# Seven products instead of eight for part of a feed-forward output matmul

### What does this kernel compute?

```python
def _swiglu(x, w_in, w_out):
    gate, up = jnp.split(x @ w_in, 2, axis=-1)
    return (jax.nn.silu(gate) * up) @ w_out
...
        h = h + 0.5 * _swiglu(_rmsnorm(h, g_ffn1[l]), w_ffn1_in[l], w_ffn1_out[l])
...
        h = h + 0.5 * _swiglu(_rmsnorm(h, g_ffn2[l]), w_ffn2_in[l], w_ffn2_out[l])
    return _rmsnorm(h, g_final)
```

### What does the change do?

In each of the four feed-forward output groups, eight of the 22 pairs of K tiles are multiplied by a form of Strassen's scheme: a 2 x 2 block product (token tiles by K tiles by column blocks) in seven products. The pairs that use it stand every second place (4 to 18 in the first group, 2 to 16 in the second), and the order of the K tiles is changed to suit. Each such pair needs four sums of weight blocks (VectorE `t_add`, rounded by ScalarE `t_high`, corrected by VectorE `t_low`), and four sums of hidden tiles, which are made while the hidden tiles are produced (`lo_corner`, `s_high`, `s_low`). Four of the products collect in the other half of PSUM and are combined with the residual after the last seven. The sums need room, so `h` leaves SBUF: the first block loads `x` again, the second stores `h` to memory and loads it back in halves (`residuals`). The last hidden chunk is turned in SBUF, and in the first block the transposes of the first half of the result move from VectorE to TensorE. Three units of each block go to GpSimd, and some loads (`ws`, `g_v`, `g_fin`) move.

```diff
+    CHUNKS = (3, 4, 5, 6, 7, 0, 1, 2)
+    SEVENS = len(CHUNKS)
+    PLACES = (range(4, 20, 2), range(2, 18, 2))
...
+    turned_out = {f: [UNIT0[f"ffn{f}_out0"] + k for k in (5, 7, 11)] for f in (1, 2)}
...
+            def residuals(f, src, first, last):
+
+                u0, u1 = UNIT0[f"ffn{f}_out0"], UNIT0[f"ffn{f}_out1"]
+                load_even(first, u0 + 20)
+                if f == 2:
+                    sp.wait_ge(h_kept, 16)
+                sp.wait_ge(last_turned, f)
+                sp.dma_start(stage[:, :, :], src[:, :, 0:GW]).then_inc(stage_loaded, 16)
+                free = seven_unit((2 * f - 1) * SEVENS + FROM_H - 1) + 2
+                load_even(u0 + 20, free + 8)
+                sp.wait_ge(unit_used, free)
+                sp.dma_start(h[:, :, GW:D], src[:, :, GW:D]).then_inc(half_back, 16)
+                load_even(free + 8, last)
...
+            def t_high(n):
+
+                act.wait_ge(t_summed, n + 1)
+                nc.scalar.activation(t_hi[:, n % 2, :, :], t_sum[:, n % 2, :, :], ACT.Copy).then_inc(t_rounded, 1)
+
+            def hi_pair(f, c, p):
+
+                u0 = UNIT0[f"ffn{f}_out{c}"]
+                hi_units(u0, 2 * p, 2 * p + 1, BLK if p in PLACES[c] else GW)
+                hi_units(u0, 2 * p + 1, 2 * p + 2)
+                if p + 1 in PLACES[c]:
+                    t_high((2 * (f - 1) + c) * SEVENS + PLACES[c].index(p + 1))
...
+            def t_add(n):
+
+                a = seven_unit(n)
+                b = a + 1
+                dve.wait_ge(raw_loaded[a % RAW], 16 * (a // RAW + 1))
+                dve.wait_ge(raw_loaded[b % RAW], 16 * (b // RAW + 1))
+                if n % (2 * SEVENS) == 0:
+                    dve.wait_ge(unit_used, UNIT0[f"ffn{1 + n // (2 * SEVENS)}_out0"])
+                elif n >= 2:
+                    dve.wait_ge(unit_used, seven_unit(n - 2) + 2)
+                b11, b12 = raw[:, a % RAW, 0:BLK], raw[:, a % RAW, BLK:GW]
+                b21, b22 = raw[:, b % RAW, 0:BLK], raw[:, b % RAW, BLK:GW]
+                t1, t2, t3, t4 = (t_sum[:, n % 2, j, :] for j in (T1, T2, T3, T4))
+                chain(nc.vector.tensor_tensor(t1, b11, b12, ALU.add))
+                nc.vector.tensor_tensor(t3, b12, b22, ALU.add)
+                chain(nc.vector.tensor_tensor(t2, t1, b22, ALU.add))
+                nc.vector.tensor_tensor(t4, t2, b21, ALU.add).then_inc(t_summed, 1)
+
+            def t_low(n):
+
+                dve.wait_ge(t_rounded, n + 1)
+                nc.vector.tensor_tensor(t_lo[:, n % 2, :, :], t_sum[:, n % 2, :, :], t_hi[:, n % 2, :, :].bitcast(F32),
+                                        ALU.subtract).then_inc(t_split, 1)
+
+            def lo_pair(f, c, p, between=None):
+
+                u0 = UNIT0[f"ffn{f}_out{c}"]
+                n = (2 * (f - 1) + c) * SEVENS
+                if p + 1 in PLACES[c]:
+                    t_add(n + PLACES[c].index(p + 1))
+                if p in PLACES[c]:
+                    a = u0 + 2 * p
+                    t_low(n + PLACES[c].index(p))
+                    dve.wait_ge(hi_ready, a + 1)
+                    nc.vector.tensor_tensor(w_lo[:, a % RAW, 0:BLK], raw[:, a % RAW, 0:BLK],
+                                            w_hi[:, a % RING, 0:BLK].bitcast(F32), ALU.subtract).then_inc(lo_ready, 1)
+                else:
+                    lo_units(u0, 2 * p, 2 * p + 1)
+                if between is not None:
+                    between()
+                lo_units(u0, 2 * p + 1, 2 * p + 2)
...
+                def fold():
+
+                    dve.wait_ge(unit_used, done(a))
+                    for t in range(TOK):
+                        nc.vector.scalar_tensor_tensor(out=stage[:, t, :], in0=bank(SET[a], t * GW, GW), scalar=0.5,
+                                                       in1=stage[:, t, :], op0=ALU.mult, op1=ALU.add).then_inc(staged, 1)
...
+            def seven(f, c, p):
...
+                pe.wait_ge(hi_ready, a + 2)
+                high_passes(p1, x11, w11, first)
+                high_passes(c11, x12, w21, False)
+                high_passes(c12, x_s4, w22, False)
+                pe.wait_ge(t_rounded, n + 1)
+                high_passes(q2, x_s2, w_t2, first)
+                high_passes(q3, x_s3, w_t3, first)
+                high_passes(q1, x_s1, w_t1, first)
+                high_passes(c21, x22, w_t4, False)
+                pe.wait_ge(t_split, n + 1)
+                low_pass(q2, x_s2, w_t2, last)
+                low_pass(q3, x_s3, w_t3, last)
+                low_pass(q1, x_s1, w_t1, last)
+                low_pass(c21, x22, w_t4, False)
+                pe.wait_ge(lo_ready, LOW[a])
+                low_pass(p1, x11, w11, last)
+                pe.wait_ge(lo_ready, LOW[a + 1])
+                low_pass(c11, x12, w21, False)
+                low_pass(c12, x_s4, w22, False).then_inc(unit_used, 2)
...
             def ffn_out(f):
                 last = f"ffn{f}_in{FG - 1}"
                 a, b = f"ffn{f}_out0", f"ffn{f}_out1"
+                m = 8 * 2 * (f - 1)
                 pe.wait_ge(taken, TAKEN[last])
-                group(a, hidT_hi, hidT_lo, 0, KF - 4)
+                pairs(f, 0, 0, PLACES[0][0])
+                pe.wait_ge(s_split, 2 * SEVENS * f)
+                pe.wait_ge(staged, STAGED[last] + TOK)
+                pairs(f, 0, PLACES[0][0], KF // 2 - 2)
                 pe.wait_ge(taken, TAKEN[last] + 2)
-                group(a, hidT_hi, hidT_lo, KF - 4, KF)
+                pairs(f, 0, KF // 2 - 2, KF // 2)
+                pe.wait_ge(combined, m + 5)
+                pairs(f, 1, 0, PLACES[1][0])
+                pe.wait_ge(staged, STAGED[a] + TOK)
                 if f == 1:
-                    group(b, hidT_hi, hidT_lo, 0, KF)
+                    pairs(f, 1, PLACES[1][0], KF // 2 - 2)
+                    pe.wait_ge(combined, m + 8 + 5)
+                    turn(from_half(stage, 0), SET[a], HALF)
+                    pairs(f, 1, KF // 2 - 2, KF // 2)
```

More of the change, by code:

```diff
@@ L72, in build, with seven_unit @@
     SET = {name: i % 2 for i, (name, _) in enumerate(groups)}
+    CHUNKS = (3, 4, 5, 6, 7, 0, 1, 2)
+    SEVENS = len(CHUNKS)
+    PLACES = (range(4, 20, 2), range(2, 18, 2))
+    FROM_H = 5
+    PAIRS = []
+    for places in PLACES:
+        seven = iter(4 * i for i in CHUNKS)
+        plain = iter([*(4 * i + 2 for i in range(SEVENS)), *range(4 * SEVENS, KF, 2)])
+        PAIRS.append([next(seven) if p in places else next(plain) for p in range(KF // 2)])
+    K_OUT = [[k + j for k in order for j in range(2)] for order in PAIRS]
+    T1, T2, T3, T4 = range(4)
+    S2, S3, S4 = range(3)
+    def seven_unit(n):
+        c = n // SEVENS % 2
+        return UNIT0[f"ffn{1 + n // (2 * SEVENS)}_out{c}"] + 2 * PLACES[c][n % SEVENS]
     def done(group):
         return UNIT0[group] + UNITS[group]
-    pool_units = [*range(UNIT0["ffn1_in0"] + 7, UNIT0["ffn1_in0"] + 15, 2), *range(UNIT0["mix_out0"] + 5, done("mix_out0"), 2),
+    turned_out = {f: [UNIT0[f"ffn{f}_out0"] + k for k in (5, 7, 11)] for f in (1, 2)}
+    pool_units = [*range(UNIT0["ffn1_in0"] + 7, UNIT0["ffn1_in0"] + 15, 2), *turned_out[1],
+                  *range(UNIT0["mix_out0"] + 5, done("mix_out0"), 2),
                   *range(UNIT0["mix_out1"] + 1, done("mix_out1"), 2), *range(UNIT0["q0"] + 5, UNIT0["q0"] + 13, 2),
-                  *(UNIT0[name] + k for name in ("k1", "v0") for k in (5, 7, 8, 10, 12, 14))]
+                  *(UNIT0[name] + k for name in ("k1", "v0") for k in (5, 7, 8, 10, 12, 14)), *turned_out[2]]
     LOW = {}
@@ L159, in build @@
     big = extra + 8 * KB
+    SLOT = P * 4 * 3
+    s_at = [extra + i * SLOT for i in range(5)] + [big + 2 * KF * KB] + [BASE + i * SLOT for i in range(10)]
+    s_hi = [put(f"s_hi{i}", [P, 3, P], F32R, at=s_at[2 * i]) for i in range(SEVENS)]
+    s_lo = [put(f"s_lo{i}", [P, 3, P], F32R, at=s_at[2 * i + 1]) for i in range(SEVENS)]
+    s_sum = [put(f"s_sum{i}", [P, 3, P], F32, at=s_at[2 * i + 1]) for i in range(SEVENS)]
+    t_hi = put("t_hi", [P, 2, 4, BLK], F32R, at=BASE + 16 * KB)
+    t_lo = put("t_lo", [P, 2, 4, BLK], F32R, at=BASE + 32 * KB)
+    t_sum = put("t_sum", [P, 2, 4, BLK], F32, at=BASE + 32 * KB)
     hidT_hi = put("hidT_hi", [P, KF, SEQ], F32R, at=big)
     hidT_lo = put("hidT_lo", [P, KF, SEQ], F32R, at=big + KF * KB)
+    hid_sum = put("hid_sum", [P, KF, SEQ], F32, at=big + KF * KB)
+    last_hid = put("last_hid", [P, 4, SEQ], F32, at=at_scratch)
     yT_hi = put("yT_hi", [P, KD, SEQ], F32R, at=big)
@@ L227, in build @@
         gfin_loaded = sem("gfin_loaded")
+        t_summed = sem("t_summed")
+        t_rounded = sem("t_rounded")
+        t_split = sem("t_split")
+        corner_copied = sem("corner_copied")
+        s_summed = sem("s_summed")
+        s_rounded = sem("s_rounded")
+        s_split = sem("s_split")
+        last_turned = sem("last_turned")
+        product_copied = sem("product_copied")
+        combined = sem("combined")
+        h_kept = sem("h_kept")
+        stage_loaded = sem("stage_loaded")
```

(190 more changed lines are left out.)

67 lines of the change are left out of this document (43 added, 24 removed).

### What did one profiled run look like?

One profiled execution on the slowest core, in us unless ns is written; L12 is line 12 of the kernel. 1 busy time (PEld: TensorE's weight loads), 2 busy tenths in 40 slices (PEclk: granted clock), 3 DMA queues, 4 the chain that ended last, 5 costly groups with the idle time before them and its releaser, 6 DMA issues.

```text
span 2134.1 us, 23529 instructions
## 1 busy us (share of the span) xinstructions
PE 2123.1 (99%) x9477; PEld 1762.4 (83%) x9477; DVE 1459.8 (68%) x1755; ACT 964.6 (45%) x1090; POOL 89.9 (4%) x42
## 2 busy tenths in 40 slices
PE   9999999999999999999999999999999999999998
PEld 7888888888888888888888888888888888888887
DVE  6776667666474677898888884687776667664544
ACT  6444444444344444444554444445444444443433
POOL 2000000000000000004300220000000000000000
PEclk9999999999999999999999999999999999999999
DMA  7666666665556666755556554566666666655564
GB/s 257 208 195 191 195 192 194 196 193 192 195 189 196 186 201 204 221 183 192 191 190 198 166 177 159 188 206 199 196 192 193 195 190 196 193 194 194 193 193 147
DMA packets 160401, 412.65 MB, mean 193 GB/s; under 512 B 12716, under 2 KB 14628, under 8 KB 160164
## 3 DMA queue, kind: packets, MB, share of 16 engines
q1 hardware_dynamic: 81728, 210.00, 31.7%
q10 hardware_dynamic: 78564, 201.15, 31.0%
HBM read 409.01 MB, written 2.10 MB: 193 GB/s over the span
## 4 chain that ended last, share of the span: by engine, by line
PE 99%; ACT 0%; DMA 0%; DVE 0%; SPq 0%; issue 0%; ACTq 0%; DVEq 0%
PE ps L1196 97%; PE ps L1223 1%; DMA raw<-in_w_ffn_in 0%; PE ps L1364 0%; DVE h L1125 0%; ACT scratch L657 0%; PE ps L1210 0%; SPq L310 0%; DVE ms_part L1140 0%; ACT w_hi L379 0%; DVE xT_lo L710 0%; ACT xT_hi L390 0%; ACT h L679 0%; SPq L295 0%; ACT h L681 0%
## 5 line engine op out<-in xcount | busy, mean ns | idle before, releaser
L702 DVE TENSOR_TENSOR w_lo<-raw,w_hi 128x1024 fp32r<-128x1024 f32 x734 | 908.4, 1246 | 564.9 <-ACT w_hi L379 558.1
L379 ACT ACTIVATE w_hi<-raw 128x1024 fp32r<-128x1024 f32 x767 | 806.0, 1061 | 979.9 <-PE ps L1196 908.5
L1196 PE MATMUL ps<-w_hi,xT_hi 128*128 128x512 f32 x1848 | 494.5, 389 | 0.1
L1196 PE MATMUL ps<-w_hi,xT_lo 128*128 128x512 f32 x1848 | 493.9, 389 | 0.0
L1196 PE MATMUL ps<-w_lo,xT_hi 128*128 128x512 f32 x1848 | 493.9, 389 | 0.0
L1196 PEld LDWEIGHTS ps<-w_hi,xT_lo 128*128 128x128 f32 x1848 | 347.0, 188 | 72.1
L1196 PEld LDWEIGHTS ps<-w_lo,xT_hi 128*128 128x128 f32 x1848 | 347.0, 188 | 71.9
L1196 PEld LDWEIGHTS ps<-w_hi,xT_hi 128*128 128x128 f32 x1848 | 346.7, 188 | 72.2 <-DVE xT_lo L710 0.5
L762 DVE STREAM_TRANSPOSE ps<-stage 32x256 f32<-32x256 f32 (+1 forms) x464 | 241.5, 520 | 8.6
L1196 PE MATMUL ps<-w_hi,hidT_hi 128*128 128x512 f32 x700 | 188.5, 389 | 0.0
L1196 PE MATMUL ps<-w_hi,hidT_lo 128*128 128x512 f32 x700 | 188.5, 389 | 0.0
(11 more groups left out here) (144 smaller groups left out, 909.6 us busy)
## 6 DMA issues: line engine op xcount, KB each, us to landing
raw<-in_w_ffn_in SPq DMA_DIRECT2D x178, 512.0 KB, 4.7
raw<-in_w_ffn_in ACTq DMA_DIRECT2D x173, 512.0 KB, 4.6
raw<-in_w_ffn_out SPq DMA_DIRECT2D x88, 512.0 KB, 4.5
raw<-in_w_ffn_out ACTq DMA_DIRECT2D x88, 512.0 KB, 4.5
raw<-in_w_mix_in SPq DMA_DIRECT2D x40, 512.0 KB, 4.0
raw<-in_w_mix_in ACTq DMA_DIRECT2D x40, 512.0 KB, 4.1
raw<-in_w_mix_out SPq DMA_DIRECT2D x16, 512.0 KB, 4.6
raw<-in_w_mix_out ACTq DMA_DIRECT2D x16, 512.0 KB, 4.5
```

Of the source, the lines that this page charges most:

```text
L379: nc.scalar.activation(w_hi[:, u % RING, :], raw[:, u % RAW, :], ACT.Copy).then_inc(hi_ready, 1)
L702: nc.vector.tensor_tensor(w_lo[:, u % RAW, :], raw[:, u % RAW, :], w_hi[:, u % RING, :].bitcast(F32), ALU.subtract).then_inc(lo_ready, 1)
L1196: ins = nc.tensor.matmul(bank(s, t * GW + b * BLK, BLK), xs[:, k, t * P:(t + 1) * P], ws_[:, (unit0 + k) % (RING if ws_ is w_hi else RAW), ...
```

### How fast was the old version?

| | before |
|---|---|
| time, median of 3 runs | 2136.78 us (2136.11 to 2136.96) |
| span of the profiled execution | 2134.1 us |
| TensorE busy | 2123.1 us (99%), mean granted clock 0.999 |
| VectorE busy | 1459.8 us (68%) |
| ScalarE busy | 964.6 us (45%) |
| GpSimd busy | 89.9 us (4%) |
| transfers | 412.65 MB, 193 GB/s over the span |
| chain that ended last | PE 99%, of it line 1196 (the matmul of `mul_units`) 97% |

### What was predicted before the run?

TensorE was taken to bound the kernel everywhere; 2136.8 - 21.8 (96 matmuls dropped) + 2 (transposes) + 6 (group starts) = 2123 us, range 2116 to 2136.

### Did it help?

Change in run time: +1.9%.

The changed kernel takes 2176.38 us (2175.24 to 2180.07, 4 runs) against 2136.45 us (2136.04 to 2136.96, 4 runs): ratio 1.019, 95% interval 1.0175 to 1.0204. It is 40 us slower, where 2123 us, a faster kernel, was forecast. The profiled execution spans 2174.9 us instead of 2134.1, so 40.8 us are to be found.

What follows compares the result with a forecast made beforehand.

Steps and rivals of the forecast that it cites:

- the ring: Feed-forward output, two pairs: weight load 4.5 us, sums 2.8, correction 1.2, low matmuls 0.9; 9.8 with handovers, against TensorE's 10.2.
- ScalarE issues loads ahead of its roundings: ScalarE's program: loads issued before its roundings (2009.73 against 2010.61 us), the condition for the 9.8 us loop to hold.
- The rival that was named: Output groups: two loads leave at once after each seven, landing 1.4 us later; loop 11.2 us, 2151 us; slower 0.13.
- Two passes in turn into one PSUM bank: TensorE in the output groups: the new matmul order should keep the step of 0.227 us between neighbouring matmuls.
- The 16 transposes: Added work on TensorE: at most 3.6 us, taken as 2 us.
- VectorE fits: Output groups: VectorE needs 9.5 us for a seven and a pair in eight products, within TensorE's 10.2 us.
- The starts of groups: Start of each output group: VectorE runs late from hidden-chunk transposes or folding the finished group; 1.5 us each, 6 us in all.
- The saving: TensorE in the four output groups: 96 matmuls dropped at 0.227 us each, 21.8 us, all on the path.

### Why was the prediction wrong?

**The main cause.** The kernel loads its weights in units, the odd ones issued by ScalarE. The change makes the sums of a seven (a pair of K tiles multiplied in seven products) wait for an odd load, and ScalarE's program issues each odd load only behind its wait for the landing of the odd load before. In a round of two pairs two such loads thus follow each other. In one round of the trace these took 4.9 us and 5.6 us, then the sums 2.8 us: 13.45 us from one rounding of sums to the next (11.9 to 12.7 us on average in the four groups), against the 10.2 us that TensorE needs. VectorE corrects the low parts of the pair at hand only behind these sums, and TensorE waits 40.6 us in all for low parts of weights. With the odd loads issued by SyncE the kernel took 2131.8 us instead of 2176.4. With ScalarE as issuer, but each load issued ahead of the wait for the one before, it took 2132.8 us. Either edit leaves the products, the sums and the residual's transfers as they are, so the serial issue costs about 44 us, waits and what they bring with them.

**The step that failed.** The forecast reckoned a ring, a loop of steps of which each waits for the one before, of 9.8 us (one load of 4.5, the sums 2.8, a correction 1.2, four low matmuls 0.9, handovers) and found that it fits into 10.2. The durations held: loads land in a median of 4.4 us, a sum takes 0.69 us. What was wrong is the path: one load was counted where two stand in series, so that the ring takes 11.9 to 12.7 us on average and does not fit. The waits' after-effects, a lower clock and the restarts of TensorE, had no term at all. The forecast took from one row of before, an issue at 2009.73 ahead of roundings at 2010.61, that ScalarE issues loads ahead of its roundings. It does, but only while the data of the roundings in between has landed. There it had: before, ScalarE's roundings waited for loads of the feed-forward outputs twice, 4.9 us in all. After the change they wait 25 times, 40.8 us in all, since the rounding in between waits for its own load. (With each issue put ahead of that wait these waits stay, 40.3 us, but by then the next load is on its way.) The Trainium skill, page "PSUM — Partial Sum Buffer", section "Engine vs sequencer instructions", says that the sequencer waits for earlier instructions only to be dispatched, not to complete. The trace agrees: an issue at 543.13 us falls into a rounding that runs from 542.95 to 544.87. What stops the issue is the wait ahead of it in the program.

**The rival that was named.** Loads that land 1.4 us later were to make the ring 11.2 us and the time 2151 us. The ring did grow past 10.2, but in the median the loads land as before (4.3 and 4.4 us against 4.5); they leave later. And 2151 us left out what a wait does to the clock.

**The sum, put right.** By the span: -21.8 (96 matmuls) + 40.6 (waits) + 1.8 (transposes) + 13.1 (lower clock) + 3.4 (restarts) = 37.1 us, of 40.8 measured. The clock's term is the span times what its mean lacks to 1: 2174.9 x 0.007 = 15.2 us after, 2134.1 x 0.001 = 2.1 us before. A restart costs 0.16 us, since a matmul's record ends 0.39 us after its start where the next would start after 0.227 us, 21 times. The last 3.7 us are not assigned; the clock's mean, known to three digits, leaves up to 1.1 us either way in each of the two kernels.

**What was right.** Two passes in turn into one PSUM bank keep TensorE's step of 0.227 us; in a seven of the changed kernel, first two products, timeline of TensorE (start us, us, what):

```profile
534.43 0.39 PE L1506 MATMUL ps<-w_hi,hidT_hi 128*128 128x512 f32 x1
534.66 0.39 PE L1507 MATMUL ps<-w_hi,hidT_lo 128*128 128x512 f32 x1
534.88 0.39 PE L1506 MATMUL ps<-w_hi,hidT_hi 128*128 128x512 f32 x1
535.11 0.39 PE L1507 MATMUL ps<-w_hi,hidT_lo 128*128 128x512 f32 x1
```

The 16 transposes take 1.8 us (2 forecast):

```profile
L1463 PE MATMUL ps<-ident,stage x16: 271/272/273, 738.3 to 739.9; 128*128 128x128 f32 x16
```

VectorE fits, with 9.5 us of work forecast in 10.2: with SyncE as issuer and the rounding of the sums placed behind the pair's own roundings, VectorE was busy for 45.1 us of five rounds of 10.2 us (637.27 to 688.47 us), in which TensorE never paused.

The starts of groups, put at 6 us, came out of that size in part by luck. The forecast gave 1.5 us to each of four groups, for VectorE's extra work. With SyncE as issuer 9.0 us of waits were left, all in the first group of each block, and 5.1 us when the 1 MB reload of the residual was cut into eight pieces as well. So 3.9 us of them came from a transfer. With ScalarE issuing ahead of its wait, 8.0 of the 10.3 us left were in the second groups, and their cause stays open. The kernel with the reload cut up took 2125.95 us, near the 2123 us that the forecast's terms add up to, but it is not the kernel that was forecast. The saving and the transposes were sized rightly; the ring that the changed kernel really has, and what its waits do to the clock, were not among the terms.

### What carries over to other kernels?

When an engine both consumes loaded data and issues the next loads, write down for each issue which waits stand ahead of it in that engine's program: a wait for the previous landing makes the loads serial, however many buffers there are. It costs nothing while the rounds are longer than one landing, and it shows at once when a new consumer needs two units together. Issue loads from an idle engine, or ahead of the wait. Look also at what stands behind the late step in a third engine's program: here corrections that were ready waited behind sums that were not. And try cutting up a single transfer twice the size of the others in the same queue; here that was worth about 6 us.

### What did the runs show of the hardware that was not expected?

A short wait of TensorE can cost more than itself: beside 40.6 us of waits, 21 of them of 0.7 to 3.5 us each, the lower granted clock took another 13 us. Seven of the waits, of 2.0 to 3.5 us, went over into a stretch at 0.50 (1.2 GHz); others, of up to 2.5 us, did not. In one case four matmuls took 1.91 us behind a wait of 2.94 us, where 1.07 us is the rule; the granted clock was 0.50 in that stretch and 0.91 on average over the 20 us around it. The Trainium skill, page "TensorE: Matmul & The Clock Gate", section "Part 1: The HAM clock gate", says that the clock drops to half when TensorE has been idle. The trace agrees: the stretch behind this wait is at 0.50.

Which engine issues a load does not change how fast it lands: 4.4 us with SyncE alone, 4.3 and 4.4 us with two issuers (medians). The Trainium skill, page "DMA: Bandwidth & Descriptors", section "Issuing engines are not separate DMA queues", says that transfers run on the same 16 engines whoever starts them, and that several issuers save only the time to issue. On the time to land the traces agree. But here the place of the issue in the program was worth 44 us.

Handing units to GpSimd did not free VectorE of their time. Timelines of VectorE and of GpSimd in the changed kernel, around 493 us:

```profile
493.08 3.43 DVE L817 TENSOR_TENSOR w_lo<-raw,w_hi 128x1024 fp32r<-128x1024 f32 x1
```

```profile
493.03 2.40 POOL L421 TENSOR_TENSOR w_lo<-raw,w_hi 128x1024 fp32r<-128x1024 f32 x1 [447.39 <-ACT w_hi L444]
```

VectorE's subtraction, 1.22 us elsewhere, took 3.43 us beside GpSimd's: 2.2 us more, where the unit it gave away would have cost 1.22. Of the six units that the change gave to GpSimd, four met a subtraction of VectorE, which took 3.42 or 3.43 us each time; two met none and cost VectorE nothing. In sum about 8.8 us were lost for 7.3 us saved (an estimate from these durations). The Trainium skill, page "SBUF — State Buffer", section "Who interferes with whom", says that a VectorE instruction with two SBUF inputs contends with one of GpSimd that reads SBUF; the trace agrees.
